# Attention scores of two 64-row maps: two half-height matmuls from the two partition halves in place of two full-height ones on zero-filled queries

## The edit

Scores no longer read `qz`. Both matmuls of a pair of steps read 64 rows of `kT` and of the queries `qT` directly, map 0 from partitions 0 to 63 and map 1 from 64 to 127. They are issued one right after the other at the even step; the weighted sums and fills of the odd step follow as before. The buffers `qz`, their zeroing and the copies `query_pad` on VectorE are gone, and TensorE itself waits for the queries' moves in the first eight units.

```diff
-        qz = [V(o, BF16, 2, NB) for o in (ZRO + 2052, carve(1376))]
...
             def scores(s):
                 (b, hh), kt, c = units[s // 32], s % 32 // 2, s % 2
-                if s % 32 == 0:
-                    pe.wait_ge(*d_n.at(("qz", s // 32)))
+                if s < 256 and s % 32 == 0:
+                    for t in (0, 1, 2 + 3 * hh // 4, min(7, 2 + (96 * hh + 95) // 128)):
+                        pe.wait_ge(*ks_out[(0, 1, 2, 0, 1, 2, 0, 1)[t]].at(("q", t)))
...
                 ring_free(("e", s))
-                mm(ps[:, ring_bank["e", s], 0:NB], kT[:, hh, kt * 128:(kt + 1) * 128], qz[s // 32 % 2][:, c, :], True, True).then_inc(*pe_s.mark(s))
+                rows = slice(64 * c, 64 * c + 64)
+                mm(ps[:, ring_bank["e", s], 0:NB], kT[rows, hh, kt * 128:(kt + 1) * 128], qT[rows, hh, b * NB:(b + 1) * NB], True, True).then_inc(
+                    *pe_s.mark(s))
...
             for s in range(NSTEP + LAG):
                 u, hs = s // 32, s % 32
-                if s < NSTEP:
+                if s < NSTEP and s % 2 == 0:
                     scores(s)
+                    scores(s + 1)
...
-            def query_pad(u):
...
-                for c in range(2):
-                    copy(qz[u % 2][64 * c:64 * c + 64, c, :], qT[64 * c:64 * c + 64, hh, b * NB:(b + 1) * NB]).then_inc(
-                        *d_n.mark(("qz", u) if c else None))
...
-                    for i in range(2):
-                        ve.memset(qz[i], 0.0).then_inc(*d_g.mark(("zero", i)))
...
-                if u < 23 and hs == 13:
-                    query_pad(u + 1)
```

More of the change, by code:

```diff
@@ L1336, in vector_program @@
                 tt(KS[1][:, x0:x0 + n], RQ[1], ut[1][:, x0:x0 + n], ALU.add).then_inc(*d_g.mark(("rot", bi, 1)))
-            def query_pad(u):
[L1339 to L1346, removed]
-                for c in range(2):
-                    copy(qz[u % 2][64 * c:64 * c + 64, c, :], qT[64 * c:64 * c + 64, hh, b * NB:(b + 1) * NB]).then_inc(
-                        *d_n.mark(("qz", u) if c else None))
-            for t in range(2, 8):
-                if t == 3:
-                    ve.wait_ge(*d_g.at(("rot", 2, 1)))
-                    for i in range(2):
-                        ve.memset(qz[i], 0.0).then_inc(*d_g.mark(("zero", i)))
-                if t == 7:
-                    query_pad(0)
+            for t in range(2, 8):
                 s = (2, 0, 1, 2, 0, 1)[t - 2]
```

## The computation

```python
# qi (B, Q, H, 2, 64), k (B, S, H, 2, 64)
s = einsum('bqhcd,bkhcd->bhcqk', qi, k) * 64 ** -0.5
pr = softmax(s, axis=-1)
a = pr[:, :, 0] - lam * pr[:, :, 1]        # (B, H, Q, S)
o = einsum('bhqk,bkhd->bqhd', a, v)
```

## Where the time went without the edit

| | |
|---|---|
| time, median of 3 runs | 1931.77 us (1930.5 to 1932.78) |
| profiled execution: time, span of its slowest core | 1932.03 us, 1930.5 us |
| PE (TensorE matmul) busy | 1869.3 us, 97% |
| PEld (TensorE weight load, overlaps PE) busy | 1092.3 us, 57% |
| DVE (VectorE) busy | 993.4 us, 51% |
| ACT (ScalarE) busy | 772.5 us, 40% |
| chain that ended last | PE 91%, DMA 3%, DVE 2% |
| granted TensorE clock, core 6 | 0.994 of full speed |

### One profiled run, no edit

How to read it: one execution, slowest core, us unless ns; L and a number is a source line. 1 busy time by engine, 2 the same in 40 slices (tenths; PEclk the granted TensorE clock), 3 DMA queues, 4 the chain that set the end, 5 groups by cost and what they waited for, 6 DMA issues and landing times.

```text
span 1930.5 us, 34068 instructions; the slowest of 8 cores (1925.2 to 1930.5 us)
## 1 busy us (share of the span) xinstructions
PE 1869.3 (97%) x11850; PEld 1092.3 (57%) x11906; DVE 993.4 (51%) x1383; ACT 772.5 (40%) x1454; POOL 186.4 (10%) x282
## 2 busy tenths in 40 slices
PE   4999999999999999999999999999999999999996
PEld 1444455465556666666666545666644666544665
DVE  2654232245765555546666413666621566634687
ACT  4622201107999999853222100222200222233565
POOL 5520000000000000010000000000000000001000
PEclk9999999999999999999999999999999999999998
DMA  9773163282015456674444444444445464445513
GB/s 221 211 171 44 19 113 57 44 141 63 31 24 108 88 94 99 115 133 72 74 76 76 76 78 77 77 77 77 73 74 84 77 109 77 63 77 99 92 50 126
DMA packets 64034, 170.68 MB, mean 88 GB/s; under 512 B 10240, under 2 KB 24960, under 8 KB 63744
## 3 DMA queue, kind: packets, MB, share of 16 engines
q0 software_dynamic: 35136, 125.65, 40.4%
q1 hardware_dynamic: 28592, 42.60, 7.4%
q10 hardware_dynamic: 144, 0.26, 0.1%
HBM read 279.42 MB, written 8.39 MB: 149 GB/s over the span
## 4 chain that ended last, share of the span: by engine, by line
PE 91%; DMA 3%; DVE 2%; issue 1%; ACT 1%; POOL 1%; DVEq 0%; SPq 0%; ACTq 0%; POOLq 0%
PE ps L398 91%; DVE big L1118 2%; DMA big<-xo 2%; ACT big L843 1%; POOL big L1659 1%; DMA big<-xa 0%; DMA big<-big 0%; ACT L843 0%; DVE big L1127 0%; DVE big L1121 0%; SPq L1757 0%; POOL big L1650 0%; DVEq L1813 0%; SPq L1699 0%; SPq L1692 0%
## 5 line engine op out<-in xcount | busy, mean ns | idle before, releaser
L398 PE MATMUL ps<-big 128*128 128x342 bf16 (+4 forms) x11850 | 1869.3, 324 | 49.3 <-DVE big L1118 14.1
L398 PEld LDWEIGHTS ps<-big 128*128 128x128 bf16 (+1 forms) x11906 | 1092.3, 98 | 825.6 <-issue 99.5
L843 ACT ACTIVATE big<-big 128x1024 f32<-128x1024 f32 (+11 forms) x550 | 415.8, 779 | 870.0 <-DVE big L1118 682.7
L1118 DVE TENSOR_TENSOR big<-big 128x384 f32<-128x384 f32 (+10 forms) x446 | 297.7, 685 | 169.6 <-ACT big L843 144.5
L1121 DVE SCALAR_TENSOR_TENSOR big<-big 128x1024 f32<-128x1024 f32 (+3 forms) x252 | 272.0, 1080 | 150.3 <-ACT big L843 137.8
L843 ACT ACTIVATE big<-ps 128x342 bf16<-128x342 f32 (+1 forms) x816 | 310.9, 517 | 63.7 <-PE ps L398 56.5
L1118 DVE TENSOR_TENSOR big<-ps,big 128x1026 f32<-128x1026 f32 (+6 forms) x247 | 202.3, 838 | 239.5 <-PE ps L398 230.3
L1118 DVE TENSOR_TENSOR big<-big,ps 128x342 f32<-128x342 f32 (+1 forms) x96 | 82.8, 866 | 272.7 <-PE ps L398 272.7
L843 ACT ACTIVATE big<-ps,big 128x512 bf16<-128x512 f32 (+1 forms) x74 | 47.3, 641 | 161.0 <-PE ps L398 161.0
L1650 POOL DMA_DIRECT2D big<-wup x88 | 46.5, 528 | 543.5 <-PE ps L398 509.3
L1650 POOL DMA_DIRECT2D big<-wo x48 | 25.4, 529 | 408.9 <-PE ps L398 393.3
(11 more groups left out here) (25 smaller groups left out, 58.7 us busy)
## 6 DMA issues: line engine op xcount, KB each, us to landing
big<-wup POOLq DMA_DIRECT2D x88, 512.0 KB, 5.1
big<-wo POOLq DMA_DIRECT2D x48, 512.0 KB, 5.5
big<-wdn POOLq DMA_DIRECT2D x32, 480.0 KB, 4.9
big<-xa SPq DMA_DIRECT2D x24, 512.0 KB, 4.2
big<-xo SPq DMA_DIRECT2D x16, 512.0 KB, 10.0
big<-wg POOLq DMA_DIRECT2D x16, 512.0 KB, 11.3
big<-wdn POOLq DMA_DIRECT2D x16, 448.0 KB, 4.8
y<-big SPq DMA_DIRECT2D x32, 192.0 KB, 2.2
```

The lines of the kernel that those rows point to most:

```text
L398: return pe.matmul(out, lhsT=lhsT, rhs=rhs, start=start, stop=stop)
L843: return ac.activation(out=out, in_=in_, func=func, **kw)
L1118: return ve.tensor_tensor(out=out, in0=a, in1=b, op=op)
```

## On the chip

The kernel now needs 2.0% more time.

The changed kernel takes 1971.14 us (median) beside 1932.28 us for the kernel before: ratio 1.0201, 95% interval 1.0187 to 1.0214, so 39 us slower. The forecast was 1984 us. One of the four runs of each kernel (2294.95 and 2218.03 us) fell in a slower state, which shows as a lower granted clock on the cores of one die, and all ratios leave such runs out.

What follows compares the result with a forecast made beforehand. ScalarE was taken to set the pace in the sweep's first third, TensorE in the last two thirds with projection; losses of 43 us with projection and 14 us without made +57 us, rounded down: 1984 us, range 1916 to 2008.

Steps and rivals of the forecast that it cites:

- A change of height costs like the one to 32 columns.: Attention sweep, TensorE: switching to half height and back, twice per pair, costs what the 32-column row sums' switch does, some 330 ns.
- 330 ns for going in and out: 32-column row sums: 1.08 us between full loads' ends, less 745 ns of matmuls; taken as each pair's height-change cost.
- the forecast 0.18: Part with projection: a pair takes 149 + 330 = 480 ns for 298 before, 180 ns more.
- 43 us forecast: Last two thirds of the sweep, with projection: 237 pairs x 180 ns = 43 us lost.
- At best one matmul saved per pair.: TensorE's score pairs: two half-height matmuls may run abreast, saving at best 149 ns per pair.
- 97 ns a pair forecast: First third, without projection: TensorE's work exceeds ScalarE's by 97 ns a pair, times 144 pairs = 14 us.
- 957 ns a pair for 860: First third: TensorE's 777 ns a pair grows by 180 ns to 957, above ScalarE's 860.
- the forecast's sum: Whole sweep: 43 us with projection and 14 us without, +57 us, rounded down for what hides in waits.
- The other side, 1914 us,: Sweep: height changes drain nothing, pairs run abreast, ScalarE's idle time bounds the gain, about 7% of 241 us; faster 0.19.

## Afterwards

### Why the prediction was right

The main cause of the outcome is the change of the array's height. Each pair of 64-row score matmuls stands among full-height ones, so TensorE goes to 64 rows and back 384 times. A stand-in that keeps the paired order but needs no change of height (both scores over all 128 rows, the second cut to 16 columns) was 0.2% slower than the kernel before; the real pair was 2.0% slower. The difference, about 36 of the 39 us, is what the height changes cost in this order. Counted from the other end their share is smaller: full-height scores issued in the same paired order took 22 us more than the kernel before, and the half-height pair, with what it saves, added 17 us to that. The two costs overlap in waits, so 39 us has no single split; but without the height changes almost nothing is lost.

- **"A change of height costs like the one to 32 columns."** In kind, right. The trace before already showed weight loading stop 0.28 us on either side of a group of 32-column matmuls, and the changed kernel shows it stop 0.28 us before each pair and 0.15 us after. A single 64-row matmul of 16 columns per pair, with all else as before, cost 60 us more than the same matmul over 128 rows. The Trainium skill says in "TensorEngine Tiling (Array Packing)", Key Properties, that changing the tiling mode, not just the tile, drains the engine; the trace agrees, with these stops.
- **The term that was mis-sized: 330 ns for going in and out.** It was read from the end of the last load before a group to the end of the first load after it, less the matmuls between. Done in the same way on the changed kernel, a pair gives 0.34 us too (650.21 to 650.85 us, less 2 x 0.149). But loads run ahead of their matmuls and catch up after a stop: four come in 0.41 us where one per 0.14 us is the steady pace. By the time from one pair to the next a pair takes 0.38 us in place, so the changes cost 0.38 - 0.14 = 0.24 us. With 0.24 the part with projection loses 0.09 us a pair in place of the forecast 0.18: measured was 2 x 56 = 112 ns. There this one term makes most of the overshoot, 43 us forecast for 27 measured.
- **"At best one matmul saved per pair."** Right: with both maps on the same half, so that the two could not run abreast, the time from pair to pair was 0.14 to 0.15 us longer, one matmul. Over the whole kernel that came to only about 30 us, for 384 pairs x 0.14 us = 54 us: with projection it showed as 113 ns a pair, in the first third of the sweep as 24 ns. That TensorE took it out of waits there is likely, and not shown.
- **The first third: 97 ns a pair forecast, 2 x 49 = 98 ns measured, but for other reasons.** The forecast had TensorE's work exceed ScalarE's, 957 ns a pair for 860. With 0.24 us in the same sum it is 777 + 91 = 868 ns, 8 ns too much and not 97. The stand-in without height changes already lost 19 of the 49 ns a step there (449 ns for 430), with TensorE relieved: that share belongs to the order. So the agreement here is luck, and part of the total's with it: with 0.24 us throughout, the forecast's sum would come to 237 x 91 ns + 144 x 8 ns = 23 us, where 39 were measured. A price that was too high stood in for a cost that was left out. The direction and the mechanism were not luck.
- **What the forecast left out: the order.** Issuing both scores together with nothing else changed cost 22 us (1954.28 us). The second score asks for its bank a step earlier; in the first third ScalarE then waited 1.09 us in place of 0.39 once per unit for the sub-layer norm, and 0.30 us more for the row sums. A ring of three banks under the old order cost about as much, 18 us. Together with the height changes the order costs less: added to the kernel with the extra 64-row matmul of 16 columns, it took the ratio to the kernel before from 1.0349 to 1.0371 only. Moving the sub-layer norm ahead of the row sums won back 8 us in the changed kernel and nothing in the kernel before. How the rest of the order's cost overlaps with the height changes in the first third stays open; the shares that were measured one at a time (60 us for the height, 22 us for the order, about -30 us for running abreast) do not add up to 39.
- **The other side, 1914 us,** assumed a free change of height and a gain down to ScalarE's bound. The stand-in suggests that this was too hopeful: 500 ns a step in place of 505 with projection, and a loss before it. Even with free height changes there would have been little to win, since with projection ScalarE was only 7% away from setting the pace (idle 13 of 200 us before) and in the paired order it goes on waiting. The Trainium skill warns in "TensorEngine Tiling (Array Packing)", PSUM Bottleneck, that tiling speeds up TensorE but not the emptying of PSUM; here the exponentials are that emptying, and the trace of the stand-in agrees: TensorE stands idle 6.3 of 160 us ahead of the cut matmuls, 5.1 us of it for ScalarE.

### What to carry to other kernels

Before packing two half-height matmuls, count how often the array changes its height: in this kernel one way in and out cost 0.24 us, more than the 0.14 us that a pair abreast saves. By these figures at least two pairs in a row would have to share one way in and out before packing pays; no run tried it. Read such a cost as the time from one group to the next, not from a gap in the weight loads, which run ahead and catch up. And when one engine fills a ring of buffers that another empties, test a new order by itself: here issuing the scores in pairs cost 22 us with no work added, about as much as a ring with one bank less.

### What was not expected of the hardware

With both maps on one half of the rows, four of the eight cores were granted a lower TensorE clock at the start of the sweep, in the profiled execution. Stretches of 10 us of core 3 (length, PE busy, matmuls, granted clock, DMA share, GB/s):

```profile
430.00:440.00 10.00, 10.00 (x71) 1.00 0.62 132
440.00:450.00 10.00, 8.73 (x35) 0.68 0.44 80
450.00:460.00 10.00, 10.00 (x46) 0.50 0.00 0
...
490.00:500.00 10.00, 9.85 (x56) 0.76 0.07 15
```

and of core 5 in the same execution:

```profile
430.00:440.00 10.00, 8.96 (x60) 1.00 0.51 87
440.00:450.00 10.00, 9.17 (x64) 1.00 0.34 74
450.00:460.00 10.00, 10.00 (x69) 1.00 0.01 2
```

Core 3 went to half the clock, 1.2 GHz, for more than 40 us, and ended at 2015.1 us; core 5 stayed at 2.4 GHz and ended at 1994.1 us. On both TensorE had idled about 1 us for VectorE as the sweep began, after full-height matmuls back to back, so that idle time by itself does not tell them apart. In the changed kernel, with the maps on two halves, core 0 idled 1.16 us there and fell to half the clock as well (0.50 from 442 to 444 us), but was back at 0.99 in the next 2 us. Why one core fell and another did not stays open, and so does why some stayed down so long.
